# HGRN2 / RG-LRU diffusion step: latent pieces scaled chunk by chunk on VectorE, shifted while they are split, and most lx and v low parts on POOL

## The chip, the cores and the metric

The kernel runs on the 8 cores of one Trainium2 chip. Every core computes its own share of the tokens and keeps for itself what it needs of the others' tokens, so the cores exchange nothing while they run. The time is the device time in microseconds (us) of the slowest core. Each core has TensorE (PE, matrix products), VectorE (DVE), ScalarE (ACT), GpSimd (POOL) and SyncE (SP, which issues most DMAs). A profile shows one execution on one core, here core 7, the slowest.

## What is computed

One layer of a backbone on 256 context tokens and 1024 latent tokens, 1024 channels, fp32:

```python
h = rms_norm(x, norm1_gain) * (1.0 + sc1) + sh1            # sc1, sh1 from silu(cond) @ w_ada
hq, hf, hi, hgate, lx, lg = split(h @ w_in)
o = hgrn2(silu(hq), log(lb + (1 - lb) * sigmoid(hf)), hi)  # both directions, 4 heads
xc = dwconv_centred(lx, conv_w, conv_b)
h_lru = rglru_scan(xc, ...)                                # a = exp(-8 r softplus(-lam)), both directions
mix = concat(rms_norm(o) * silu(hgate), h_lru * gelu(lg)) @ w_out
x = x + g1 * mix
y = rms_norm(x + g2 * (square(relu(modulated(x) @ w_ff1)) @ w_ff2))
```

The change touches the first line, the splitting of the weights of lx and v, and the order of the work around them.

## The kernel before

**Exact products.** TensorE multiplies in a reduced format. Where full precision is wanted, both operands are split: hi is the operand rounded (a Copy on ScalarE into an fp32r tile), lo = operand - hi. `exact_product` (L190) issues three matmuls, hi by lo, lo by hi, hi by hi (L192 to L194). `w_hi` and `w_lo` hold three planes of 1024 columns; `PLACE` says which plane a weight tile takes and which product must be over before. `hi(n)` (L913, ScalarE) and `lo(n)` (L1470 on VectorE, L1288 on POOL) split the n-th tile of `SPLITS`: 0 to 7 are lx 0, lx 1, v 0, lx 2, v 1, lx 3, v 2, v 3, then the f tiles. The weights come through the ring `w_raw` of three tiles: SyncE loads tile n of `STREAM` when tile n - 3 is consumed, and a split tile is consumed by its `lo`.

**Head.** The input lies in three pieces (`PIECES`): p = 0 is the context with halo columns (296 columns per channel block), p = 1 and 2 are the halves of the latent tokens (512 columns each). For each piece: add positions (VectorE, L1420 and L1425), square (ScalarE, L889), `sums(p)` (TensorE, L463), root (ScalarE, L896), `invert_root(p)` (VectorE, L1430), `spread(p)` (TensorE, L473, puts 1/rms on all partitions of a bank), and `normalize(p)` (VectorE, L1437), which multiplies all 8 channel blocks by it. The modulation comes in four chunks of two channel blocks: `ada` (TensorE, L493, 8 steps), `rows` (ScalarE, L904), `turn` (TensorE, L502), `first_modulation` (VectorE, L1447 and L1450, gives `mod` and the amplitude `amp1`). Then `modulate` on both engines: one channel block of each chunk and piece gets amplitude and shift on ScalarE (L926), the other on VectorE (L1487); ScalarE makes hi of both blocks (L934), VectorE lo (L1498), in place over x. POOL copies the core's own columns before that (`copy_own`, L1270). TensorE's `lx_chunk` multiplies lx 0 and lx 1 with each chunk as it comes. `LX01` orders the six (piece, tile) pairs; `ada` and `turn` of the next chunk stand between them.

**Behind the head.** VectorE splits lx 2, computes `small_series` (18 dependent steps on 20 columns, from two small ScalarE activations at L1083 and L1084; the decays of the RG-LRU need it), and then, for each of four channel tiles t, `convolve(t)` (L1510 to L1529), `inputs(t)` (L1536 to L1541), `join(t)` (L1546) and `scans(t)` (L1554 to L1583), whose last step writes `lru_h`. For each t TensorE multiplies the gates (L572) and ScalarE makes `gates_out(t)` (L976), `decays(t)` (L988 to L992) and `gap_root(t)` (L996). `gates_out(t)` waits for `lru_h` of t - 1, because it reuses its tiles. TensorE meanwhile works through `v(half, i)`, each followed by an `ada` step of a later modulation, which needs the next weight tile. Then come q, the f tiles with the HGRN2 chain, the output projection and the MLP. Each engine executes its list in order.

## Time and profile before

| | us |
|---|---|
| median of 3 runs (lowest, highest) | 576.76 (576.12, 577.33) |
| profiled execution: its time, its span on core 7 | 578.16, 576.6 |
| spans of the eight cores | 570.1 to 576.6 |
| PE busy (share of the span) | 507.4 (88%) |
| DVE busy | 353.4 (61%) |
| ACT busy | 245.4 (43%) |
| POOL busy | 76.7 (13%) |

In rows of a timeline the first number is the start in us from the span's start, the second how long it lasted, then engine, line and operation, what is written and read, the count of instructions merged into the row, and in brackets the idle time ahead of it with what ended it. Two instructions in a row of one engine overlap by some 0.1 us in these records, so a row's length is a little over the distance to the next start. Rows of a group have a count, the busy time and the mean in ns of one. A wait is given in total, with how often and the longest.

### The profile page before, as it was taken

How to read it: one execution, taken by the hardware profiler on the slowest of the kernel's cores; microseconds unless marked ns; L12 is line 12 of the kernel's file. 1: busy time of each engine (PE TensorE's matmuls, PEld its weight loads, DVE VectorE, ACT ScalarE, POOL GpSimd, SP SyncE). 2: the span in 40 equal slices, each digit the busy share in tenths (PEclk: the TensorE clock that was granted, in tenths of full speed). 3: DMA queues.
4: the chain of work that ended last, by engine and by line, in shares of the span. 5: the costliest groups of instructions: out<-in, count | busy, mean ns of one | idle time of the engine just before them, and what ended most of it. 6: DMA issues, size and time to landing. Idle time of an engine off the chain costs nothing.

```text
span 576.6 us, 11362 instructions; the slowest of 8 cores (570.1 to 576.6 us)
## 1 busy us (share of the span) xinstructions
PE 507.4 (88%) x3758; PEld 430.3 (75%) x3758; DVE 353.4 (61%) x986; ACT 245.4 (43%) x476; POOL 76.7 (13%) x132
## 2 busy tenths in 40 slices
PE   1365997989999998799998989989899999999994
PEld 1254776778887878678886868779899999966662
DVE  2577668986968742706676674697544333656554
ACT  2334763472946539344344322452212122455532
POOL 0001110000000000142223010051003333300003
PEclk9978998998999999999998998999999999999998
DMA  8999003124531443663420320265996787878601
GB/s 229 333 335 305 13 21 135 38 78 152 147 115 52 148 147 125 180 209 111 147 76 34 111 73 1 78 234 163 341 319 199 233 246 241 232 245 271 233 1 48
DMA packets 26809, 92.23 MB, mean 160 GB/s; under 512 B 3328, under 2 KB 4864, under 8 KB 25600
## 3 DMA queue, kind: packets, MB, share of 16 engines
q1 hardware_dynamic: 25024, 87.59, 47.7%
q10 hardware_dynamic: 1728, 3.92, 2.1%
q8 instruction: 32, 0.52, 0.4%
q14 instruction: 25, 0.20, 0.1%
HBM read 90.57 MB, written 0.92 MB: 159 GB/s over the span
## 4 chain that ended last, share of the span: by engine, by line
PE 63%; DVE 13%; ACT 8%; issue 7%; DMA 6%; POOL 1%; DVEq 1%; ACTq 0%; SPq 0%; POOLq 0%
PE bank L823 12%; PE bank L192 11%; PE bank L193 10%; PE bank L194 10%; PE bank L493 3%; DMA x_lat_raw<-in_x_lat 3%; PE bank L851 3%; PE bank L789 2%; PE bank L559 2%; DMA w_raw<-in_w 2%; PE bank L572 2%; DVE decay L1618 1%; PE bank L616 1%; PE bank L594 1%; PE bank L813 1%
## 5 line engine op out<-in xcount | busy, mean ns | idle before, releaser
L823 PE MATMUL bank<-h,w_late 128*128 128x162 f32 x512 | 70.9, 300 | 0.0
L823 PEld LDWEIGHTS bank<-h,w_late 128*128 128x128 f32 x512 | 70.7, 189 | 0.0
L192 PE MATMUL bank<-h_lat_hi,w_lo 128*128 128x512 f32 x160 | 65.3, 408 | 4.1 <-DVE x_lat_raw L1437 2.9
L193 PE MATMUL bank<-h_lat_lo,w_hi 128*128 128x512 f32 x160 | 62.9, 393 | 0.0
L194 PE MATMUL bank<-h_lat_hi,w_hi 128*128 128x512 f32 x160 | 62.8, 393 | 0.0
L1898 DVE TENSOR_TENSOR w_lo<-w_late,w_hi 128x1024 fp32r<-128x1024 f32 x32 | 39.1, 1225 | 27.6 <-ACT w_hi L1241 27.6
L1241 ACT ACTIVATE w_hi<-w_late 128x1024 fp32r<-128x1024 f32 x32 | 34.0, 1061 | 25.8 <-PE bank L194 25.7
L1529 DVE SCALAR_TENSOR_TENSOR xc<-lx_padded,vecs_sb,xc 128x128 f32<-128x128 f32 (+2 forms) x160 | 43.5, 347 | 1.7
L1288 POOL TENSOR_TENSOR w_lo<-w_raw,w_hi 128x1024 fp32r<-128x1024 f32 x8 | 19.1, 2384 | 190.7 <-ACT w_hi L913 190.5
L559 PE MATMUL bank<-h_own,w_raw 128*128 128x160 f32 x256 | 37.7, 301 | 6.1 <-DMA w_raw<-in_w 2.5
L559 PEld LDWEIGHTS bank<-h_own,w_raw 128*128 128x128 f32 x256 | 35.2, 190 | 7.6 <-issue 7.6
L192 PEld LDWEIGHTS bank<-h_lat_hi,w_lo 128*128 128x128 f32 x160 | 30.6, 191 | 12.1 <-issue 6.4
L192 PE MATMUL bank<-w_hi,h_lat_lo 128*128 128x256 f32 x128 | 39.0, 305 | 0.0
L193 PE MATMUL bank<-w_lo,h_lat_hi 128*128 128x256 f32 x128 | 36.9, 288 | 0.0
L194 PE MATMUL bank<-w_hi,h_lat_hi 128*128 128x256 f32 x128 | 36.8, 287 | 0.0
L194 PEld LDWEIGHTS bank<-h_lat_hi,w_hi 128*128 128x128 f32 x160 | 30.4, 190 | 6.7
L193 PEld LDWEIGHTS bank<-h_lat_lo,w_hi 128*128 128x128 f32 x160 | 30.5, 191 | 5.3
L192 PE MATMUL bank<-h_ctx_hi,w_lo 128*128 128x296 f32 (+2 forms) x96 | 29.4, 306 | 3.7 <-DVE w_lo L1470 3.0
L1245 ACT ACTIVATE ff_ctx<-z 128x32 f32<-128x32 f32 x32 | 7.3, 230 | 53.2 <-DVE z L1912 53.2
L1907 DVE TENSOR_TENSOR z<-bank,rstd 128x160 f32<-128x160 f32 x32 | 10.4, 324 | 30.1 <-POOL ff_lo L1339 26.8
L192 PEld LDWEIGHTS bank<-w_hi,h_lat_lo 128*128 128x128 f32 x128 | 25.1, 196 | 5.0 <-issue 5.0
L194 PE MATMUL bank<-h_ctx_hi,w_hi 128*128 128x296 f32 (+2 forms) x96 | 28.6, 298 | 0.0
(236 smaller groups left out, 1115.8 us busy)
## 6 DMA issues: line engine op xcount, KB each, us to landing
w_late<-in_w SPq DMA_DIRECT2D x72, 512.0 KB, 4.9
w_raw<-in_w SPq DMA_DIRECT2D x64, 512.0 KB, 4.4
mod_w<-in_w_mod SPq DMA_DIRECT2D x8, 1024.0 KB, 18.1
x_lat_raw<-in_x_lat SPq DMA_DIRECT2D x2, 2048.0 KB, 21.2
lru_w_sb<-in_lru_w ACTq DMA_DIRECT2D x4, 640.0 KB, 5.0
x_ctx_raw<-in_x_ctx SPq DMA_DIRECT2D x1, 1184.0 KB, 8.1
pos_cols_sb<-in_pos_cols SPq DMA_DIRECT2D x1, 640.0 KB, 11.1
x_own_sb<-in_x_own SPq DMA_DIRECT2D x1, 640.0 KB, 5.4
```

Source lines behind the costliest of these rows:

```text
L192: nc.tensor.matmul(out, w_lo, x_hi, start=start, stop=False)
L193: nc.tensor.matmul(out, w_hi, x_lo, start=False, stop=False)
L194: return nc.tensor.matmul(out, w_hi, x_hi, start=False, stop=stop)
L493: ins = mm(bank[32 * j:32 * j + cond.shape[-1], 0:w], cond[:, k, :], weights[:, w * j:w * (j + 1)], start=k == 0, stop=k == KT - 1)
L559: ins = mm(g.bank[bk.bank(tile)][:, 0:OWN], g.raw_tile(tile)[:, k * P:(k + 1) * P], g.h_own[:, k, :], start=k == 0, stop=k == KT - 1)
L572: ins = mm(g.bank[bk.bank(name)][:, at:at + n], g.lru_w[:, 2 * r + ax, :], g.xc[t % 2][:, c0:c0 + n], start=True, stop=True)
L823: ins = mm(g.bank[bk.bank(("ff1", m))][:, 0:OWN + 2], g.late[:, n % LATE_RING, k * P:(k + 1) * P], g.h2[:, k, :], start=k == 0, stop=k == ...
L851: ins = mm(g.bank[bk.bank(("ff2", 2))][NC * q:NC * (q + 1), 0:FF2_CTX], g.ff_ctx[:, i, :], g.late[:, n % LATE_RING, FF2_CTX * q:FF2_CTX * ...
L1241: do(g.w_hi[:, j % 3, :], g.late[:, n % LATE_RING, :], ACT.Copy).then_inc(g.ff2_hi, 1)
L1288: g.nc.gpsimd.tensor_tensor(g.w_lo[:, s, :], g.raw_tile(tile), g.w_hi[:, s, :].bitcast(F32), ALU.subtract).then_inc(g.lo_ready, 1)
L1529: link("conv", stt(out, lx, w, out, ALU.mult, ALU.add))
L1898: tt(g.w_lo[:, j % 3, :], g.late[:, (KT + FF_BLOCKS + j) % LATE_RING, :], g.w_hi[:, j % 3, :].bitcast(F32), ALU.subtract).then_inc(g.ff2_l ...
```

## The change

Latent pieces are no longer normalized in one pass. ScalarE copies the spread 1/rms from the bank into a new SBUF tile `rstd_wide` (`widen`), VectorE multiplies each channel block of a chunk by amplitude and `rstd_wide` in one instruction (`scale_latent`), ScalarE makes hi with the shift as its bias (`shift_latent`), and VectorE makes lo as (x + shift) - hi (`low_latent`). POOL adds the shift to the core's own latent columns (`own_latent`). The context piece keeps its path: `normalize_context`, `modulate_context`, `low_context` and `own_context` do for it what `normalize(0)`, `modulate`, `low_parts` and `copy_own` did. lx 2 moves ahead of v 0 in the weight stream and takes the plane that nothing holds, `hi(2)` stands in chunk 2, and `lo(1)` to `lo(7)` are on POOL; only `lo(0)` stays on VectorE. The root of piece 1 is inverted between the two position sums of piece 2, `ada` of chunk 0 is cut in two around `spread(1)`, `spread(2)` comes after the first two products, the two small activations stand in chunk 1, and the first six steps of `small_series` stand ahead of chunk 3; the other twelve are `small_softplus`.

```diff
...
-STREAM = ([("lx", 0), ("lx", 1), ("v", 0), ("lx", 2), ("v", 1), ("lx", 3)] + ada_part(2) + [("v", 2), ("v", 3)]
+STREAM = ([("lx", 0), ("lx", 1), ("lx", 2), ("v", 0), ("v", 1), ("lx", 3)] + ada_part(2) + [("v", 2), ("v", 3)]
...
-PLACE = {("lx", 0): (0, None), ("lx", 1): (2, None), ("v", 0): (1, None), ("lx", 2): (0, ("lx", 0, 2)),
-         ("v", 1): (2, ("lx", 1, 2)), ("lx", 3): (0, ("lx", 2, 2)), ("v", 2): (1, ("v", 0, 9)), ("v", 3): (2, ("v", 0, 9)),
-         ("f", 0): (0, ("lx", 3, 2)), ("f", 1): (1, ("v", 1, 9)), ("f", 2): (2, ("v", 1, 9)), ("f", 3): (0, ("f", 0, 1)),
-         ("f", 4): (1, ("f", 0, 4)), ("f", 5): (2, ("f", 1, 1)), ("f", 6): (0, ("f", 1, 4)), ("f", 7): (1, ("f", 2, 1))}
-V_PAIR_PLACE = 1
+PLACE = {("lx", 0): (0, None), ("lx", 1): (2, None), ("lx", 2): (1, None), ("v", 0): (0, ("lx", 0, 2)),
+         ("v", 1): (2, ("lx", 1, 2)), ("lx", 3): (1, ("lx", 2, 2)), ("v", 2): (0, ("v", 0, 9)), ("v", 3): (2, ("v", 0, 9)),
+         ("f", 0): (1, ("lx", 3, 2)), ("f", 1): (0, ("v", 1, 9)), ("f", 2): (2, ("v", 1, 9)), ("f", 3): (1, ("f", 0, 1)),
+         ("f", 4): (0, ("f", 0, 4)), ("f", 5): (2, ("f", 1, 1)), ("f", 6): (1, ("f", 1, 4)), ("f", 7): (0, ("f", 2, 1))}
+V_PAIR = slice(0, 3, 2)
...
+        self.rstd_wide = at("rstd_wide", [P, 2, HALF_L], self.v_at + 8 * KB)
...
+    pe.wait_ge(g.cond_ready, 3)
+    for k in range(HALF_K):
+        ada(ADA_PARTS[0], k)
     spread(1)
-    pe.wait_ge(g.cond_ready, 3)
-    for k in range(KT):
+    for k in range(HALF_K, KT):
         ada(ADA_PARTS[0], k)
     sums(2)
     turn(ADA_PARTS[0])
-    spread(2)
     for chunk in range(CHUNKS):
         for i, (p, t) in enumerate(LX01 if chunk < CHUNKS - 1 else sorted(LX01, key=lambda unit: unit[1])):
             lx_chunk(chunk, p, t)
+            if chunk == 0 and i == 1:
+                spread(2)
             if chunk < CHUNKS - 1:
-                if i == 1:
+                if i == (1 if chunk else 2):
                     for k in range(KT):
                         ada(ADA_PARTS[chunk + 1], k)
-                if i == 2:
+                if i == (2 if chunk else 3):
                     turn(ADA_PARTS[chunk + 1])
...
+    def widen(p):
+        name = ("spread", p)
+        bk.wait_full(act, name)
+        bk.read(do(g.rstd_wide[:, p - 1, :], g.bank[bk.bank(name)][:, :], ACT.Copy), name)
...
+    def shift_latent(chunk, p):
+        r, c0, n = PIECES[p]
+        act.wait_ge(g.scaled, 2 * chunk + p)
+        for k in range(CK * chunk, CK * (chunk + 1)):
+            ins = do(g.h_hi[r][:, k, c0:c0 + n], g.x[r][:, k, c0:c0 + n], ACT.Identity, bias=g.m_(k, 1))
+            if k % 2:
+                ins.then_inc(g.hi_made, 1)
...
-    square(2, (7, upper), (8, lower))
+    square(2, (7, upper))
+    square(2, (8, lower))
+    widen(1)
     rows(ADA_PARTS[0])
+    hi(0)
+    hi(1)
     root(2)
-    hi(0)
-    modulate(0, 0)
-    hi(1)
-    modulate(0, 1)
-    modulate(0, 2)
+    modulate_context(0)
+    shift_latent(0, 1)
+    widen(2)
+    shift_latent(0, 2)
     rows(ADA_PARTS[1])
-    act.wait_ge(g.small_dve, 3)
-    do(g.small[:, 0, :], g.small[:, 5, :], ACT.Sigmoid).then_inc(g.small_act, 1)
-    do(g.small[:, 7, :], g.small[:, 6, :], ACT.Exp, scale=-1.0).then_inc(g.small_act, 1)
     for chunk in range(1, CHUNKS):
-        for p in range(3):
-            modulate(chunk, p)
+        modulate_context(chunk)
+        for p in (1, 2):
+            shift_latent(chunk, p)
+        if chunk == 1:
+            act.wait_ge(g.small_dve, 3)
+            do(g.small[:, 0, :], g.small[:, 5, :], ACT.Sigmoid).then_inc(g.small_act, 1)
+            do(g.small[:, 7, :], g.small[:, 6, :], ACT.Exp, scale=-1.0).then_inc(g.small_act, 1)
+        if chunk == 2:
+            hi(2)
         if chunk < CHUNKS - 1:
             rows(ADA_PARTS[chunk + 1])
...
     gates_out(0)
+    hi(5)
     decays(0)
-    hi(5)
...
+    def own_latent(chunk):
+        pool.wait_ge(g.scaled, 2 * chunk + 1)
+        for k in range(CK * chunk, CK * (chunk + 1)):
+            ins = g.nc.gpsimd.tensor_scalar(g.h_own[:, k, 0:NL], g.x["L"][:, k, SLOTS * NL:HALF_L], g.m_(k, 1), None, ALU.add)
+        ins.then_inc(g.own_copied, 1)
...
-    for chunk in range(CHUNKS):
-        copy_own(chunk)
+    own_context(0)
+    lo(1)
+    own_latent(0)
+    for chunk in range(1, CHUNKS):
+        own_context(chunk)
+        own_latent(chunk)
+        if chunk == 2:
+            lo(2)
     first_f = SPLITS.index(("f", 0))
+    for n in range(3, first_f):
+        lo(n)
...
+        if p == 2:
+            invert_root(1)
...
+    def scale_latent(chunk, p):
         r, c0, n = PIECES[p]
-        name = ("spread", p)
-        bk.wait_full(dve, name)
-        x = g.x[r][:, :, c0:c0 + n]
-        bk.read(tt(x, x, g.bank[bk.bank(name)][:, 0:n].unsqueeze(1).broadcast_to([P, KT, n]), ALU.mult), name)
+        dve.wait_ge(g.amp_ready, chunk + 1)
+        bk.wait_read(dve, ("spread", p))
+        for k in range(CK * chunk, CK * (chunk + 1)):
+            x = g.x[r][:, k, c0:c0 + n]
+            ins = stt(x, x, g.amp1[:, k, 1:2], g.rstd_wide[:, p - 1, :], ALU.mult, ALU.mult)
+        ins.then_inc(g.scaled, 1)
...
+    def low_latent(chunk, p):
         r, c0, n = PIECES[p]
-        if p < 2:
-            dve.wait_ge(g.own_copied, 2 * chunk + p + 1)
-        for i in range(CK // 2):
-            dve.wait_ge(g.hi_made, CK // 2 * (3 * chunk + p) + i + 1)
-            k = CK * chunk + 2 * i
-            part = (slice(None), slice(k, k + 2), slice(c0, c0 + n))
-            tt(g.h_lo[r][part], g.x[r][part], g.h_hi[r][part].bitcast(F32), ALU.subtract).then_inc(g.lo_made, 1)
+        if p == 1:
+            dve.wait_ge(g.own_copied, 2 * chunk + 2)
+        for k in range(CK * chunk, CK * (chunk + 1)):
+            if k % 2 == 0:
+                dve.wait_ge(g.hi_made, CK // 2 * (3 * chunk + p) + k % CK // 2 + 1)
+            part = (slice(None), k, slice(c0, c0 + n))
+            ins = stt(g.h_lo[r][part], g.x[r][part], g.m_(k, 1), g.h_hi[r][part].bitcast(F32), ALU.add, ALU.subtract)
+            if k % 2:
+                ins.then_inc(g.lo_made, 1)
...
     add_positions(1)
-    normalize(0)
+    normalize_context()
     add_positions(2)
-    invert_root(1)
-    normalize(1)
     first_modulation(0)
-    modulate(0, 0)
+    modulate_context(0)
     lo(0)
+    scale_latent(0, 1)
+    low_context(0)
     invert_root(2)
-    low_parts(0, 0)
-    lo(1)
-    modulate(0, 1)
-    low_parts(0, 1)
-    normalize(2)
-    modulate(0, 2)
-    low_parts(0, 2)
+    low_latent(0, 1)
+    scale_latent(0, 2)
+    low_latent(0, 2)
     for chunk in range(1, CHUNKS):
         first_modulation(chunk)
-        modulate(chunk, 0)
-        modulate(chunk, 1)
-        low_parts(chunk, 0)
-        modulate(chunk, 2)
-        low_parts(chunk, 1)
-        low_parts(chunk, 2)
-    lo(2)
-    small_series()
-    lo(3)
+        modulate_context(chunk)
+        scale_latent(chunk, 1)
+        low_context(chunk)
+        scale_latent(chunk, 2)
+        low_latent(chunk, 1)
+        low_latent(chunk, 2)
+        if chunk == 2:
+            small_series()
+    small_softplus()
     convolve(0)
-    lo(4)
     convolve(1)
-    lo(5)
     inputs(0)
     join(0)
     scans(0)
     convolve(2)
     inputs(1)
     join(1)
-    lo(6)
-    lo(7)
     scans(1)
     modulation(2)
     convolve(3)
...
```

VectorE, from chunk 2's latent scaling of piece 2 to chunk 3. Before (`x_lat_raw` is x, `h_lat_lo` its low part):

```order
L1487 TENSOR_SCALAR x_lat_raw<-x_lat_raw,amp_50,mod 128x512
L1498 TENSOR_TENSOR h_lat_lo<-x_lat_raw,h_lat_hi 128x2x512 x2
L1447 TENSOR_TENSOR mod<-bank,vecs_sb 128x4 x2
L1450 SCALAR_TENSOR_TENSOR amp_50<-mod,vecs_sb 128x4
L1481 TENSOR_TENSOR x_ctx_raw<-x_ctx_raw,amp_50 128x2x20
L1483 TENSOR_TENSOR x_ctx_raw<-x_ctx_raw,mod 128x2x20
L1487 TENSOR_SCALAR x_ctx_raw<-x_ctx_raw,amp_50,mod 128x276
```

After:

```order
L1479 SCALAR_TENSOR_TENSOR x_lat_raw<-x_lat_raw,amp_50,rstd_wide 128x512 x2
L1547 SCALAR_TENSOR_TENSOR h_lat_lo<-x_lat_raw,mod,h_lat_hi 128x512 x4
L1420 TENSOR_SCALAR small<-small 128x20
L1421 TENSOR_SCALAR small<-small 128x20
L1423 TENSOR_SCALAR small<-small 128x20
L1424 RECIPROCAL small<-small 128x20
L1425 TENSOR_TENSOR small<-small 128x20
L1426 TENSOR_TENSOR small<-small 128x20
L1490 TENSOR_TENSOR mod<-bank,vecs_sb 128x4 x2
```

The wide affine and the normalizing are replaced by four-fold 512-column work, and six small steps stand between two chunks.

POOL, with what each row waits for. Before, its copies of the core's own columns in chunks 2 and 3 and the first f tiles' `w_lo`:

```order
L1270 COPY h_own<-x_ctx_raw 128x2x32 [waits affine,affine2]
L1270 COPY h_own<-x_lat_raw 128x2x128 [waits affine,affine2]
L1270 COPY h_own<-x_ctx_raw 128x2x32 [waits affine,affine2]
L1270 COPY h_own<-x_lat_raw 128x2x128 [waits affine,affine2]
L1288 TENSOR_TENSOR w_lo<-w_raw,w_hi 128x1024 [waits hi_ready,lo_ready] x4
```

After, from its first work on, chunk 0 and the beginning of chunk 1:

```order
L1285 COPY h_own<-x_ctx_raw 128x2x32 [waits affine,affine2]
L1309 TENSOR_TENSOR w_lo<-w_raw,w_hi 128x1024 [waits hi_ready,lo_ready]
L1290 TENSOR_SCALAR h_own<-x_lat_raw,mod 128x128 [waits scaled]
L1290 TENSOR_SCALAR h_own<-x_lat_raw,mod 128x128
L1285 COPY h_own<-x_ctx_raw 128x2x32 [waits affine,affine2]
```

Seven further `w_lo` come ahead of the f tiles: the one shown in chunk 0, one behind `own_latent` of chunk 2, five behind chunk 3.

ScalarE, from chunk 0's last piece (before) and chunk 1's first (after) to the rows of chunk 2. Before:

```order
L934 ACTIVATE h_lat_hi<-x_lat_raw 128x2x512 [waits affine,affine2]
L904 ACTIVATE mod_rows<-bank 128x128 [waits ada_used,rows_turned]
L1083 ACTIVATE small<-small 128x20 [waits small_dve]
L1084 ACTIVATE small<-small 128x20
L926 ACTIVATE x_ctx_raw<-x_ctx_raw,mod,amp_50 128x276 [waits bank_free0,amp_ready,mod_ready]
L934 ACTIVATE h_ctx_hi<-x_ctx_raw 128x592 [waits affine,halo_scaled,affine2]
```

After:

```order
L943 ACTIVATE h_lat_hi<-x_lat_raw,mod 128x512 [waits scaled]
L943 ACTIVATE h_lat_hi<-x_lat_raw,mod 128x512
L943 ACTIVATE h_lat_hi<-x_lat_raw,mod 128x512 [waits scaled]
L943 ACTIVATE h_lat_hi<-x_lat_raw,mod 128x512
L1101 ACTIVATE small<-small 128x20 [waits small_dve]
L1102 ACTIVATE small<-small 128x20
L908 ACTIVATE mod_rows<-bank 128x128 [waits ada_used,rows_turned]
```

The two small activations moved from behind `rows` of chunk 1 to ahead of `rows` of chunk 2.

## Rows read from the trace of the kernel before

**Rows 1.** TensorE's waits from 93 to 240 us: in total, times, longest.
```profile
PE bank L493 <- DMA w_raw<-in_w: 3.1, 1, 3.1
...
PE bank L192 <- DVE w_lo L1470: 3.0, 1, 3.0
```

**Rows 2.** Timeline of VectorE, head: start, us, instruction, count, idle before.
```profile
42.27 0.23 DVE L1447 TENSOR_TENSOR mod<-bank,vecs_sb 128x4 f32<-128x4 f32 x2 [1.36 <-PE bank L502]
...
44.12 1.22 DVE L1470 TENSOR_TENSOR w_lo<-w_raw,w_hi 128x1024 fp32r<-128x1024 f32 x1
...
50.81 4.42 DVE L1437 TENSOR_TENSOR x_lat_raw<-x_lat_raw,bank 128x4096 f32<-128x4096 f32 x1
...
58.59 0.22 DVE L1447 TENSOR_TENSOR mod<-bank,vecs_sb 128x4 f32<-128x4 f32 x2
```

**Rows 3.** Timeline of TensorE, head.
```profile
39.72 2.18 PE L463 MATMUL bank<-squares,ones 128*32 128x128 f32 x64
...
46.34 1.39 PE L473 MATMUL bank<-rstd,spread 128*128 128x128 f32 x8 [4.18 <-DVE rstd L1430]
...
47.38 0.59 PE L192 MATMUL bank<-h_ctx_hi,w_lo 128*128 128x296 f32 x1
...
50.58 1.96 PE L493 MATMUL bank<-mod_w,cond_wide 128*32 128x128 f32 x64
```

**Rows 4.** Timeline of VectorE, chunks 2 and 3 and the RG-LRU tiles.
```profile
68.57 0.23 DVE L1447 TENSOR_TENSOR mod<-bank,vecs_sb 128x4 f32<-128x4 f32 x2 [1.43 <-PE bank L502]
...
77.89 0.23 DVE L1447 TENSOR_TENSOR mod<-bank,vecs_sb 128x4 f32<-128x4 f32 x2 [1.87 <-PE bank L502]
...
84.13 1.23 DVE L1498 TENSOR_TENSOR h_lat_lo<-x_lat_raw,h_lat_hi 128x1024 fp32r<-128x1024 f32 x1 [0.69 <-ACT h_lat_hi L934]
...
93.39 0.23 DVE L1510 TENSOR_TENSOR lx_padded<-halo,halo_mask_sb 128x4 f32<-128x4 f32 x2
...
124.42 1.23 DVE L1470 TENSOR_TENSOR w_lo<-w_raw,w_hi 128x1024 fp32r<-128x1024 f32 x1 [0.81 <-ACT w_hi L913]
...
127.19 1.65 DVE L1541 SCALAR_TENSOR_TENSOR lx_padded<-lx_padded,r 128x1440 f32<-128x1440 f32 x1
...
142.12 0.32 DVE L1583 TENSOR_TENSOR lru_h<-r 128x160 f32<-128x160 f32 x1
...
167.47 2.35 DVE L1470 TENSOR_TENSOR w_lo<-w_raw,w_hi 128x1024 fp32r<-128x1024 f32 x2
...
178.30 0.32 DVE L1583 TENSOR_TENSOR lru_h<-r 128x160 f32<-128x160 f32 x1
```

**Rows 5.** Timeline of ScalarE: squares, table load, gates of tiles 1 and 2.
```profile
33.42 1.91 ACT L889 ACTIVATE squares<-x_lat_raw 128x2048 f32<-128x2048 f32 x1 [0.29 <-DVE x_lat_raw L1425]
...
57.53 1.28 ACT L1083 ACT_TABLE_LOAD   x1
...
144.66 1.28 ACT L976 ACT_TABLE_LOAD   x1 [1.16 <-PE bank L572]
...
178.75 1.28 ACT L976 ACT_TABLE_LOAD   x1 [1.76 <-DVE lru_h L1583]
```

**Rows 6.** Groups by form over the span: count, busy us, mean ns.
```profile
L1288 POOL TENSOR_TENSOR w_lo<-w_raw,w_hi 128x1024 fp32r<-128x1024 f32 x8 | 19.1, 2384 | 190.7 <-ACT w_hi L913 190.5
...
L1529 DVE SCALAR_TENSOR_TENSOR xc<-lx_padded,vecs_sb,xc 128x512 f32<-128x512 f32 x16 | 12.0, 748 | 0.0
...
L926 ACT ACTIVATE x_lat_raw<-x_lat_raw,mod,amp 128x512 f32<-128x512 f32 x8 | 6.4, 803 | 5.8 <-DVE x_lat_raw L1437 5.8
```

**Rows 7.** Timelines of VectorE and POOL where a POOL w_lo runs.
```profile
137.98 0.66 DVE L1554 TENSOR_TENSOR_SCAN r<-dec,tiny,ig 128x128 f32<-128x128 f32 x2
...
238.39 2.71 DVE L1554 TENSOR_TENSOR_SCAN r<-dec,tiny,ig 128x128 f32<-128x128 f32 x2
...
238.64 2.38 POOL L1288 TENSOR_TENSOR w_lo<-w_raw,w_hi 128x1024 fp32r<-128x1024 f32 x1 [156.85 <-ACT w_hi L913]
...
299.01 2.48 DVE L1609 TENSOR_SCALAR f<-f,small 128x32 f32<-128x32 f32 x1
```

83 lines of the change are left out of this document (42 added, 41 removed).

## The prediction

> **What bounds the kernel now.** I read four views. The page first, whose busy shares stand in the table above: TensorE works for nearly nine tenths of the span, which suggests that each of its stalls is worth its length. Then TensorE's waits from the last projection chunk to the forget gates: two long ones, 3.1 us for a weight tile and 3.0 us for a w_lo tile [rows 1]. The change goes for both. The third view, VectorE's own timeline, says that they are not what sets the end. From 85.4 us on VectorE runs nearly without a gap: the small series, lo(2), lo(3), two convolutions with lo(4) between, lo(5) (at 84.13, 93.39, 124.42, 127.19) [rows 4], and the recurrences of lru_h that end at 142.4 and 178.6 [rows 4]. ScalarE starts the gates of tile 2 at 178.75, 0.1 us after the second, and waited for it [rows 5]; TensorE waits for ScalarE there. So the chain to follow is: head, VectorE through two tiles of the RG-LRU, then TensorE and the rest, which shifts as a block. The gates of tile 1 waited for TensorE, with 1.2 us to spare against VectorE (at 144.66, after 1.16 of waiting) [rows 5].
>
> I use five marks. D1, D2, D3: VectorE begins chunk 1, 2, 3 (mod<-bank), before at 58.59, 68.57, 77.89 [rows 2, 4]. U: the gap product of tile 0, 127.19. S1, S2: lru_h of tiles 0 and 1 done, 142.4 and 178.6 [rows 4].
>
> **Unit costs.** A w_lo on POOL takes 2.38 us [rows 6]. On VectorE it takes 1.22 (at 44.12) [rows 2], and two in a row 2.35 (at 167.47) [rows 4], so 1.15 from start to start. The new VectorE instruction, scalar_tensor_tensor over 512 columns, stands in the trace only in the convolution: 0.75 us [rows 6]. The 1024-wide subtraction at 84.13 takes 1.23 [rows 4], so half of it is 0.61; I take 0.65 start to start, between those ends. So a latent piece costs VectorE 4 x 0.65 = 2.6 where it had a 0.54 affine and a 1.23 subtraction, but normalize, 4.42 for one piece (at 50.81) [rows 2], is gone twice. ScalarE's shift is an Identity over 512 columns, 0.80 [rows 6], 1.5 a pair with the overlap of two in a row. POOL's new own_latent: two tensor_scalar of 128 columns, not in the trace; by its columns a w_lo of 1024 [rows 6] gives 0.3 for 128, and a fixed part could double it; I take 0.55, near the upper end.
>
> **What decides: a POOL w_lo stops VectorE.** At 238.64 POOL started a w_lo; two scans of VectorE that take 0.66 together at 137.98 took 2.71 [rows 7]. At 299.01 a tensor_scalar over no more than 32 columns took 2.48, beside another w_lo. POOL gets in between two VectorE instructions, and VectorE then stands for all of the 2.4 us. Seven w_lo move, lo(1) to lo(7), and each lands beside work for which VectorE is already awaited. Taking 1.15 from VectorE thus gives it 2.38 of standing. The bounds of this cost are 0 (no meeting) and 2.38; rows 7 put it at the upper end, and the forecast takes 2.38.
>
> The Trainium skill, "SBUF — State Buffer", section "Who interferes with whom", says that a VectorE instruction with two SBUF inputs contends with a GpSimd instruction that reads SBUF and the later one blocks fully, and that one with at most one SBUF input outside the two-port modes does not. This speaks against the change twice: normalize read its factor from a bank, the new product reads rstd_wide from SBUF. Rows 7 agree with the stop; that normalize would have passed beside POOL no run here shows. By it the five w_lo beside convolutions and scans cost as I count them.
>
> **Head, to D1.** Inverting the root of piece 1 ahead of the low positions lets spread(1) and the sums of piece 2 start earlier. The last squares of piece 2 end at 35.3 now (at 33.42) [rows 5]; they come one reciprocal (about 0.95) later, 36.3. Half of the sums (2.18 in all (at 39.72) [rows 3]) is done by then if spread(1) and the first half of the modulation sums are through, so they end between 37.4 and 38.4; I take 37.8, where it is 41.9 now. First modulation at 38.35 instead of 42.27 [rows 2]; lo(0) follows 1.85 later as now (42.27 to 44.12), at 40.2. It ends at 41.35. Now POOL: its copy, 0.2, then lo(1), whose inputs are there. VectorE gets 0.65 of scale_latent in, stands 2.38, does the other 0.65 and the context low part 0.75: 46.0. TensorE starts its projections at 46.1 (47.38 now [rows 3]). The two context pieces took 3.2 from 47.38 to the modulation sums at 50.58 [rows 3]; I take 3.0 for them: 49.1. spread(2), 1.39 (at 46.34) [rows 3]: 50.4. widen(2) 0.6, scaling 1.3, shift 1.5, low part 1.3, and four handovers of 0.1: **D1 = 55.5, 3.1 earlier**. normalize(2) with its 4.4 is what leaves this path.
>
> **Chunk 1, D1 to D2 (9.98 now).** Affine of the context until +1.4, scaling with POOL's copy between 1.5, context low part 0.75, scaling of piece 2 with two own_latent between 2.4: +6.15. ScalarE: shift until +7.75. Then the Sigmoid and Exp of the small constants with two table loads: two loads of 1.28 (at 57.53) [rows 5] and 0.4, 2.95. In the new order they stand ahead of rows(2), which TensorE's turn(2) waits for: rows until +11.0, turn 0.4: **11.45, so 1.5 more**. Before, they stood behind rows(1), with only chunk 1's context behind them. TensorE idles some 2 us there.
>
> **Chunk 2, D2 to D3 (9.32 now).** The same until VectorE ends its last low part at +9.1, but hi(2) made w_hi ready at +8.8, so POOL's lo(2) takes the next 2.38. Behind it wait six instructions of small_series, now ahead of chunk 3, at 0.29 each (85.36 to 93.39 holds eighteen of them and two w_lo with their waits [rows 4]: 8.03 - 2.3 - 0.5 over 18): 1.75. **13.3, so 4.0 more.** If instructions on 20 columns were not stopped, this is 10.9, 1.6 more.
>
> **D3 to U (49.3 now).** Low parts end at +9.1 (+7.5 now); the twelve small instructions left 3.5; two convolutions 28.9 (93.39 to 124.42 less 1.3 for lo(4) and 0.8 of waiting [rows 4]), three POOL w_lo, lo(3), lo(4), lo(5), each in this stretch: 7.1; two products and waits 1.8: **50.4, 1.1 more**. Off VectorE: lo(2) to lo(5), 4.6, their waits, and the six small instructions. TensorE would start lx 2 at about D3 + 14 = 94.3 (93.73 now) without the 3.0 wait, and no longer waits 3.1 for the tile behind lo(5), but then waits for the convolution. Both stalls were cover for VectorE: they go, and the time does not.
>
> **S1 to S2 (36.2 now).** ScalarE can take the gates of tile 1 at once, 1.2 earlier. But lo(6) and lo(7) now stop VectorE for 2 x 2.38 in the scans where they cost 2.35 (at 167.47) [rows 4]. 36.2 - 1.2 + 2.4 = 37.4, **1.3 more** with the handovers. The later w_lo were on POOL already.
>
> **Sum.** -3.1 + 1.5 + 4.0 + 1.1 + 1.3 = +4.8 us. The profiled execution has a span of 576.6 us and took 578.16, 1.4 above the median of the runs, 576.76. The sum is made inside that span, so it would read 581.4, and I add it to the median: **581.6 us**. The terms that could be off: own_latent and the 0.65 (two pairs a piece) by 0.5 a chunk, the small series by 2.4, the head by 1.5: 577.8 to 584.0 for this case.
>
> **Rivals.**
> *No mutual stop* (a faster result). If w_lo on POOL ran beside VectorE: D1 would be 2.4 earlier, 53.1, chunk 1 would take 11.45 - 1.4 = 10.05 (own_latent and the copy pass), chunk 2 13.3 - 2.4 - 1.4 = 9.5: D3 = 72.7, 5.2 before now. TensorE then becomes the bound: it starts lx 2 5.2 earlier, and both stalls go, 6.2: 565. For it: POOL and VectorE seldom meet in the trace. Against it: the stretched instructions [rows 7]. Chance 0.08.
> *TensorE is the bound after all.* If VectorE's delay is absorbed, the time is TensorE's: chunk 3 ends at 94.3, 3.6 later than the 90.7 at which the 3.0 wait began, and both stalls leave, 6.2 [rows 1]: 574.2. It decides if lru_h ends before TensorE reaches the gates. Against it: the row at 178.75 waits for lru_h already now [rows 5]. Chance 0.10.
> *Two of the terms are less.* The small instructions slip past POOL (2.4 less) and rows(2) or the head is 2 us better than costed: 577.2, between 574.5 and 579. Chance 0.17.
> *The change doesn't shorten the head at all*, D1 as now because the weights of chunk 0 land late: 584.7. Chance 0.05.
>
> **Chances.** My forecast 0.60. A measurement of this kernel can tell 0.2%, 1.2 us, from no change. Faster by more than that 0.23 (the first two rivals, 0.18, and 0.05 of the third), within 0.12 (0.10 of the third, 0.02 of the forecast), slower 0.65. The range reaches from 575.0 to 585.0 and leaves out the first two rivals.
>
> **What would show it.** Right: VectorE instructions of 2.4 to 3 us beside each POOL w_lo in the head and convolutions; TensorE starting near 46; mod rows of chunk 2 behind two table loads; D3 near 80; lru_h of tile 0 near 146 and of tile 1 near 183; no TensorE wait for w_lo of lx 2. Wrong: w_lo on POOL and two-input VectorE work overlapping at normal lengths, D3 before 77, or gates of tile 2 that wait for TensorE.

## The result and the profile after

The changed kernel takes 583.5 to 584.5 us, the kernel before 576.1 to 577.3: the ratio is 1.0124 (1.0107 to 1.0142), 7.2 us or 1.2% slower. The predicted 581.6 has the sign and two thirds of the size. Two runs of the changed kernel, 605.5 and 620.0, were disturbed (one die at a lower granted clock); ratios here and below leave such runs out.

The profiled run took 584.49 us with a span of 582.9, on core 1, where the profile of before was of core 7. The cores begin their work at slightly different times after their first instruction, so below I compare lengths between marks rather than times. D0 is VectorE's first mod<-bank, J1 and J2 are VectorE's joins of tiles 1 and 2 (ig<-ig,lx_padded), U1 and U2 their gap products, S3 and S4 lru_h of tiles 2 and 3. The lengths are means of cores 1, 5 and 7; x is VectorE's first add of positions to latent columns.

| stretch | forecast of the difference | before | after | difference |
|---|---|---|---|---|
| x to D1 | -3.1 | 36.5 | 34.5 | -2.0 (core 7 alone -2.95) |
| D1 to D2 | +1.5 | 9.98 | 10.10 | +0.1 |
| D2 to D3 | +4.0 | 9.32 | 12.26 | +2.9 |
| D3 to U | +1.1 | 49.3 | 50.5 | +1.2 |
| S1 to S2 | +1.3 | 35.7 | 38.2 | +2.5 (core 7 +2.0) |
| S2 to S3 | 0 | 32.2 | 33.6 | +1.4 |
| S3 to S4 | 0 | 32.4 | 32.6 | +0.1 |
| sum | +4.8 | | | +6.2 |

In the mean of all eight cores, x to S4 is 6.4 longer and the stretch from S4 to the end 0.7. For those 0.7 no run here shows a cause; the granted clock of the cores is 0.970 to 0.976, where it was 0.976 to 0.987, which goes the same way, but it was not separated. Two groups of instructions by line and shape (after; busy time, mean ns of one, the idle time before them and its releasers; before, POOL made eight w_lo of 2384 ns [rows 6]):

```profile
L1309 POOL TENSOR_TENSOR w_lo<-w_raw,w_hi 128x1024 fp32r<-128x1024 f32 x15 | 37.8, 2518 | 182.9 <-ACT w_hi L917 182.6
...
L1547 DVE SCALAR_TENSOR_TENSOR h_lat_lo<-x_lat_raw,mod,h_lat_hi 128x512 fp32r<-128x512 f32 x16 | 13.2, 882 | 3.8 <-POOL h_own L1290 2.3 <-ACT h_lat_hi L943 1.5
```

Fifteen w_lo on POOL now, each 134 ns longer in the mean. TensorE's share of the span is 88% in both. VectorE in the head, then POOL beside it (timeline of after: start, length, engine and line, operation, count, idle before with its releaser):

```profile
38.58 0.23 DVE L1490 TENSOR_TENSOR mod<-bank,vecs_sb 128x4 f32<-128x4 f32 x2 [3.60 <-PE bank L504]
...
41.25 3.49 DVE L1479 SCALAR_TENSOR_TENSOR x_lat_raw<-x_lat_raw,amp,rstd_wide 128x512 f32<-128x512 f32 x2
44.66 0.76 DVE L1536 TENSOR_TENSOR h_ctx_lo<-x_ctx_raw,h_ctx_hi 128x592 fp32r<-128x592 f32 x1
...
54.40 1.41 DVE L1547 SCALAR_TENSOR_TENSOR h_lat_lo<-x_lat_raw,mod,h_lat_hi 128x512 fp32r<-128x512 f32 x2 [1.53 <-ACT h_lat_hi L943]
56.91 0.23 DVE L1490 TENSOR_TENSOR mod<-bank,vecs_sb 128x4 f32<-128x4 f32 x2 [1.10 <-PE bank L504]
...
41.48 2.71 POOL L1309 TENSOR_TENSOR w_lo<-w_raw,w_hi 128x1024 fp32r<-128x1024 f32 x1
```

The first modulation is at 38.58, forecast 38.35. lo(1) on POOL starts 0.2 us into scale_latent, and two VectorE instructions that take 1.41 elsewhere take 3.49. The context's low parts end at 45.4, forecast 46.0. The latent low parts of chunk 0 end at 55.8, but D1 comes at 56.91, behind another 1.1 of waiting for TensorE's turn. VectorE's chunks 1 to 3 and the start of the first convolution (timeline of after):

```profile
67.00 0.23 DVE L1490 TENSOR_TENSOR mod<-bank,vecs_sb 128x4 f32<-128x4 f32 x2 [1.83 <-PE bank L504]
...
72.53 4.89 DVE L1547 SCALAR_TENSOR_TENSOR h_lat_lo<-x_lat_raw,mod,h_lat_hi 128x512 fp32r<-128x512 f32 x4 [0.64 <-POOL h_own L1290]
...
79.26 0.23 DVE L1490 TENSOR_TENSOR mod<-bank,vecs_sb 128x4 f32<-128x4 f32 x2 [0.17 <-DVE small L1426]
...
92.84 6.84 DVE L1578 TENSOR_SCALAR xc<-lx_padded,vecs_sb 128x128 f32<-128x128 f32 x10
```

The mod rows are D2 and D3. Chunk 2 holds the stop that the prediction put there: four low parts take 4.89 where chunk 1's take 2.74, and the small series follows before D3. The first taps of the convolution, ten tensor_scalar, take 6.84 where the second convolution's ten take 2.65. POOL's rows for the same stretch:

```profile
74.47 2.40 POOL L1309 TENSOR_TENSOR w_lo<-w_raw,w_hi 128x1024 fp32r<-128x1024 f32 x1 [2.12 <-ACT w_hi L917]
...
93.31 2.40 POOL L1309 TENSOR_TENSOR w_lo<-w_raw,w_hi 128x1024 fp32r<-128x1024 f32 x1 [8.70 <-ACT w_hi L917]
96.88 2.71 POOL L1309 TENSOR_TENSOR w_lo<-w_raw,w_hi 128x1024 fp32r<-128x1024 f32 x1 [1.16 <-ACT w_hi L917]
120.20 2.40 POOL L1309 TENSOR_TENSOR w_lo<-w_raw,w_hi 128x1024 fp32r<-128x1024 f32 x1 [20.61 <-ACT w_hi L917]
```

74.47 lies in the low parts, 93.31 and 96.88 in the first taps, 120.20 in the second convolution. The rest of VectorE's chain to lru_h of tile 2 (timeline of after):

```profile
99.79 11.17 DVE L1580 SCALAR_TENSOR_TENSOR xc<-lx_padded,vecs_sb,xc 128x128 f32<-128x128 f32 x40
...
114.61 13.32 DVE L1580 SCALAR_TENSOR_TENSOR xc<-lx_padded,vecs_sb,xc 128x128 f32<-128x128 f32 x40
...
129.89 1.65 DVE L1592 SCALAR_TENSOR_TENSOR lx_padded<-lx_padded,r 128x1440 f32<-128x1440 f32 x1
...
161.95 1.65 DVE L1592 SCALAR_TENSOR_TENSOR lx_padded<-lx_padded,r 128x1440 f32<-128x1440 f32 x1
168.81 1.66 DVE L1597 TENSOR_TENSOR ig<-ig,lx_padded 128x1440 f32<-128x1440 f32 x1 [5.21 <-ACT lx_padded L1007]
...
170.84 2.97 DVE L1605 TENSOR_TENSOR_SCAN r<-dec,vecs_sb,ig 128x512 f32<-128x512 f32 x1
173.74 2.54 DVE L1605 TENSOR_TENSOR_SCAN r<-dec,ig 128x128 f32<-128x128 f32 x1
...
200.22 1.65 DVE L1592 SCALAR_TENSOR_TENSOR lx_padded<-lx_padded,r 128x1440 f32<-128x1440 f32 x1
206.22 1.66 DVE L1597 TENSOR_TENSOR ig<-ig,lx_padded 128x1440 f32<-128x1440 f32 x1 [4.35 <-ACT lx_padded L1007]
```

The forty multiply-add taps at 99.79 pass alone in 11.17; those at 114.61 take 13.32 with lo(5) inside. At 170.84 the first scans of tile 1 stand beside lo(6) and lo(7), 2.97 and 2.54 where the same two of tile 2 take 1.27 and 0.40. And there is a wait that the prediction lacks: join 1 is 6.9 us behind its product on all eight cores, join 2 6.0, while before join 1 was 5.3 to 7.0 behind (6.6 on core 7) and join 2 4.6. ScalarE's rows say why (timeline of after, then one row of before, core 7):

```profile
63.24 1.28 ACT L1101 ACT_TABLE_LOAD   x1
...
66.19 0.26 ACT L908 ACTIVATE mod_rows<-bank 128x128 f32<-128x128 f32 x1
...
202.95 0.38 ACT L971 ACTIVATE v_tok<-bank 128x256 f32<-128x256 f32 x1 [3.22 <-PE bank L194]
203.35 1.28 ACT L1007 ACT_TABLE_LOAD   x1
...
197.31 1.28 ACT L996 ACT_TABLE_LOAD   x1 [0.15 <-DVE lx_padded L1541]
```

At 63.24 begins the first of two table loads ahead of rows(2), as forecast. At 203.35 the root of the gap of tile 2 starts 1.5 us after the end of the gap product, since it stands in ScalarE's order behind the fifth v product of half 1, which TensorE delivered at 202.95. Before, at 197.31, the same root had waited 0.15 for VectorE's product and so was in time. TensorE's waits from 93 to 240 us (total, times, longest):

```profile
PE bank L573 <- ACT r L987: 5.8, 2, 3.0
PE bank L573 <- DVE xc L1580: 2.2, 1, 2.2
```

The two waits of [rows 1] are gone. In their place TensorE waits for VectorE's convolution and for ScalarE's reads of the gates.

### The profile page after: what moved, and what is told of

It reads as the page before. It is cut to its first block, busy times and chain, and to the rows that moved or that the text cites. A ratio compares the mean times of both kernels' runs of the same rounds, so it can differ in the third digit from the quotient of the medians.

```text
span 582.9 us, 11378 instructions; the slowest of 8 cores (577.3 to 582.9 us)
## 1 busy us (share of the span) xinstructions
PE 510.5 (88%) x3758; PEld 431.9 (74%) x3758; DVE 358.5 (62%) x993; ACT 243.2 (42%) x478; POOL 102.1 (18%) x143
## 4 chain that ended last, share of the span: by engine, by line
PE 58%; DVE 20%; ACT 7%; issue 6%; DMA 5%; POOL 2%; DVEq 1%; SPq 0%; ACTq 0%; POOLq 0%
PE bank L827 12%; PE bank L192 10%; PE bank L193 8%; PE bank L194 8%; DVE xc L1580 4%; DMA x_lat_raw<-in_x_lat 3%; PE bank L855 3%; PE bank L495 3%; PE bank L793 2%; DVE r L1605 2%; PE bank L560 2%; DVE xc L1578 2%; DMA w_raw<-in_w 1%; DVE x_lat_raw L1479 1%; PE bank L573 1%
## 5 line engine op out<-in xcount | busy, mean ns | idle before, releaser
L1309 POOL TENSOR_TENSOR w_lo<-w_raw,w_hi 128x1024 fp32r<-128x1024 f32 x15 | 37.8, 2518 | 182.9 <-ACT w_hi L917 182.6
L1580 DVE SCALAR_TENSOR_TENSOR xc<-lx_padded,vecs_sb,xc 128x128 f32<-128x128 f32 (+2 forms) x160 | 45.6, 358 | 1.7
L560 PEld LDWEIGHTS bank<-h_own,w_raw 128*128 128x128 f32 x256 | 35.2, 190 | 7.4 <-issue 7.2
L573 PE MATMUL bank<-xc,lru_w_sb 128*128 128x160 f32 (+2 forms) x96 | 24.8, 418 | 8.0 <-ACT r L987 5.8
L192 PEld LDWEIGHTS bank<-h_ctx_hi,w_lo 128*128 128x128 f32 x96 | 18.7, 195 | 14.3 <-issue 14.1
```

The costliest lines, as they stand in the source:

```text
L192: nc.tensor.matmul(out, w_lo, x_hi, start=start, stop=False)
L560: ins = mm(g.bank[bk.bank(tile)][:, 0:OWN], g.raw_tile(tile)[:, k * P:(k + 1) * P], g.h_own[:, k, :], start=k == 0, stop=k == KT - 1)
L573: ins = mm(g.bank[bk.bank(name)][:, at:at + n], g.lru_w[:, 2 * r + ax, :], g.xc[t % 2][:, c0:c0 + n], start=True, stop=True)
L1309: g.nc.gpsimd.tensor_tensor(g.w_lo[:, s, :], g.raw_tile(tile), g.w_hi[:, s, :].bitcast(F32), ALU.subtract).then_inc(g.lo_ready, 1)
L1580: link("conv", stt(out, lx, w, out, ALU.mult, ALU.add))
```

## The experiments

Theory: a w_lo on POOL stops VectorE for nearly its whole length, and VectorE's chain decides the time up to S4. Rivals: TensorE's new order in the head made the loss; or the place of the w_lo doesn't matter.

**All of the moved w_lo back on VectorE.** Everything else stays changed.

```diff
 gpsimd_program:
-    lo(1)
-        if chunk == 2:
-            lo(2)
-    for n in range(3, first_f):
-        lo(n)
 vector_program:
     invert_root(2)
+    lo(1)
...
+    lo(2)
     small_softplus()
+    lo(3)
     convolve(0)
+    lo(4)
     convolve(1)
+    lo(5)
...
     join(1)
+    lo(6)
+    lo(7)
     scans(1)
```

> The changed kernel with lo(1) to lo(7) back on VectorE, at their places of the kernel before; scaling, shift, slots and everything else stay changed. Stop theory (a w_lo on GpSimd, 2.4 us, stops VectorE for its whole length, on VectorE it costs 1.15): scale_latent(0,1) 3.5 -> 1.3 against 1.15 added, the low parts of chunk 2 4.9 -> 2.5, the convolutions lose 6.4 of stop and take 3.5 to 4.6 of w_lo, the scans of tile 1 lose 3.8 and take 2.3. U (the gap product of tile 0) comes at 123.5 instead of 129.9, the third lru_h at about 206 instead of 216.9, the run takes 573.5 us (571.5 to 577), less than the kernel before. Rival, that TensorE's order in the head (lx 2 in the first slots, the ada matmuls late) made the loss: 583 to 585, U stays within 1 us of 129.9. Rival, that GpSimd's place costs nothing and the seven w_lo only load VectorE: 587 to 592.

Measured: 573.26 us, ratio to before 0.9923 (0.9899 to 0.9948), as forecast; both rivals are out. The rest of the change is worth about 3.9 us, and the seven w_lo on POOL cost about 11: in the mean of eight cores 8.8 from x to S4 and 1.4 behind S4. VectorE's marks on core 5 (timeline):

```profile
48.95 1.41 DVE L1474 SCALAR_TENSOR_TENSOR x_lat_raw<-x_lat_raw,amp,rstd_wide 128x512 f32<-128x512 f32 x2 [3.67 <-ACT rstd_wide L922]
...
55.89 0.23 DVE L1485 TENSOR_TENSOR mod<-bank,vecs_sb 128x4 f32<-128x4 f32 x2 [2.57 <-PE bank L504]
...
65.99 0.23 DVE L1485 TENSOR_TENSOR mod<-bank,vecs_sb 128x4 f32<-128x4 f32 x2 [1.84 <-PE bank L504]
...
76.11 0.23 DVE L1485 TENSOR_TENSOR mod<-bank,vecs_sb 128x4 f32<-128x4 f32 x2 [0.17 <-DVE small L1421]
...
123.80 1.65 DVE L1587 SCALAR_TENSOR_TENSOR lx_padded<-lx_padded,r 128x1440 f32<-128x1440 f32 x1
```

From D1 on the lengths are 10.1, 10.1 and 47.7, against 10.1, 12.3 and 50.5 in the changed kernel: 2.1 us come back in chunk 2, 2.8 from D3 to U, 2.7 from S1 to S2 and 1.0 from S2 to S3. But in this run nothing comes back ahead of D1: D0 to D1 is 18.2 here in the mean of the three cores and 18.1 with lo(1) on POOL. TensorE on core 5, where it is 18.6, shows what D1 waits for:

```profile
42.17 0.58 PE L192 MATMUL bank<-h_ctx_hi,w_lo 128*128 128x296 f32 x1 [5.03 <-DVE h_ctx_lo L1531]
...
49.10 0.76 PE L192 MATMUL bank<-h_lat_hi,w_lo 128*128 128x512 f32 x1 [1.25 <-ACT rstd_wide L922]
...
55.51 0.27 PE L504 MATMUL bank<-ident_sb,mod_rows 128*128 128x128 f32 x1
```

TensorE starts 4.9 us behind D0 instead of 7.0, and works at the lower of its two levels: the granted clock is 0.50 (1.2 GHz) from 42 to 52 us, behind a stretch of 5.0 in which it did nothing, and 1.00 (2.4 GHz) from 54 on. It makes the context products and spread(2), waits 1.25 for ScalarE's widening, and makes the latent and the ada products and the turn at 55.51. VectorE sits idle 3.67 and 2.57 us in between. So D1 is set by the exchange between TensorE and ScalarE.

It does not follow that lo(1) on POOL costs nothing at D1. In this run five of the eight cores stay at the clock of 0.50 for some 10 us behind TensorE's start, and there D0 to D1 is 18.5 to 18.7. On the other three the clock is back after 6 us, and it is 17.2. In the changed kernel the clock is back after 3.0 to 5.4 us, and D0 to D1 is 17.7 to 18.6. Four later runs below have lo(1) on VectorE too (the roots ahead, rows(2) first, and the two repeats): on 29 of their 32 cores D0 to D1 is 16.2 to 17.2, on three it is 18.5 to 18.7. In the mean of eight cores their D1 comes 33.2 to 33.6 behind x, against 34.7 in this run and 34.4 to 35.2 in the five runs with lo(1) on POOL. In the second series alone it is 33.2 and 33.6 against 34.4 and 35.2. So lo(1) on POOL costs about 1 us at D1, not its 2.4.

**The kernel before, with lo(2) to lo(7) moved to POOL and nothing else.**

```diff
 gpsimd_program:
         copy_own(chunk)
     first_f = SPLITS.index(("f", 0))
+    for n in range(2, first_f):
+        lo(n)
 vector_program: lo(2) to lo(7) removed
```

> The kernel before with one part of the change alone: lo(2) to lo(7) taken from VectorE to GpSimd, behind its six copies of h_own. Stop theory: six times 2.4 - 1.15 = +7.5 us on VectorE's chain, less what falls into its idle stretches (lo(2) beside chunk 3 of the modulation or the small series, lo(7) maybe in the wait ahead of join 1), so +4 to +7.5, 580.8 to 584.3 us, likeliest 583. Rival, that GpSimd's work lies beside VectorE's and frees it: six times 1.15 = -6.9, 570 to 572. Rival, that the loss of the change came from the head alone: 576 to 578.

Measured: ratio 1.0212 (1.0127 to 1.0296), a wide interval; the quickest run took 587.44. The direction is as forecast, the size is missed: x to S4 is 10.8 us longer in the mean of eight cores. D3 to U took 50.6, +1.3, but S1 to S2 took 43.3 on core 5 and 39.4 on core 1 (34.9 and 36.0 before). Rows of core 5: POOL, TensorE's waits, ScalarE:

```profile
128.11 2.92 POOL L1288 TENSOR_TENSOR w_lo<-w_raw,w_hi 128x1024 fp32r<-128x1024 f32 x1 [34.55 <-ACT w_hi L913]
...
PE bank L572 <- DVE xc L1531: 6.1, 1, 6.1
PE bank L493 <- DMA w_raw<-in_w: 3.9, 1, 3.9
...
149.92 1.28 ACT L976 ACT_TABLE_LOAD   x1 [1.15 <-PE bank L572]
```

New is the wait of 6.1 for VectorE's xc, which all eight cores have and none had before: TensorE's gate products of tile 0 end 42.2 behind D3 on core 5, where they ended at 36.9. In the kernel before, hi(5) stands behind decays(0) on ScalarE, which follow those gates, and lo(5) on POOL then ends 54.5 behind D3, where VectorE had it done 47.8 behind on the same core. The granted clock is 0.50 over 135 to 140 us, and the gates of tile 1 start at 149.92 instead of 142.19. The wait for the weight tile itself is hardly a longer one: 1.7 to 4.0 over the eight cores, and 1.7 to 3.5 before. The changed kernel has hi(5) ahead of decays(0), lo(5) done 43.3 behind D3 on core 5, and no wait for that tile. How much of the excess belongs to the late gates, to this order and to the clock stays open; none was run by itself.

**Three w_lo twice.** In the changed kernel, lo(3), lo(4) and lo(5) are preceded by a second instruction of the kind under test.

```diff
 def lo(n):  # gpsimd_program
+        if n in (3, 4, 5):
+            g.nc.gpsimd.tensor_tensor(g.w_lo[:, s, :], g.raw_tile(tile), g.w_hi[:, s, :].bitcast(F32), ALU.subtract).then_inc(g.extra, 1)
+            pool.wait_ge(g.extra, n - 2)
         g.nc.gpsimd.tensor_tensor(g.w_lo[:, s, :], g.raw_tile(tile), ...
```

> The changed kernel with lo(3), lo(4) and lo(5) each computed twice on GpSimd (the same tensor_tensor, the same output). Stop theory: three more stops of 2.4 us in the two convolutions, U at 129.9 + 7.2 = 137.1 (135.5 to 137.5), the run 584.1 + 7.2 = 591.3 us (589 to 593). Rival, no stop or one of a part of the length: GpSimd has the time (18% busy) and the first v tile is wanted by TensorE only some 30 us later, so 584 to 585.5 and U within 0.5 of 129.9.

Measured: D3 to U is 57.3 in the mean of the three cores against 50.5: +6.8 us, 2.3 for each. The ratio to before is 1.0356 (1.0300 to 1.0412), more than forecast; but this time, 596 to 600 us, was set by cores whose granted clock was 0.92 and says little. Cores 4 to 7, at 0.96, span 585.9 to 589.3 in the profiled run, where after has 578.7 to 580.7: 7 to 9 us more, where 7.2 was forecast. The taps of the two convolutions on core 5 (VectorE):

```profile
91.93 11.10 DVE L1581 TENSOR_SCALAR xc<-lx_padded,vecs_sb 128x128 f32<-128x128 f32 x10
...
117.97 15.57 DVE L1583 SCALAR_TENSOR_TENSOR xc<-lx_padded,vecs_sb,xc 128x128 f32<-128x128 f32 x40
```

Ten taps: 11.10 with four w_lo, 6.84 with two, 2.65 with none. Forty: 15.57, 13.32, 11.17. So 2.1 to 2.25 us of stop for a w_lo of 2.4.

**A copy, and a memset, in the same place.**

```diff
-            g.nc.gpsimd.tensor_tensor(g.w_lo[:, s, :], g.raw_tile(tile), g.w_hi[:, s, :].bitcast(F32), ALU.subtract)
+            g.nc.gpsimd.tensor_copy(g.w_lo[:, s, :], g.raw_tile(tile))
```

> As the kernel with the three w_lo computed twice, but the added instruction is a copy of w_raw (one input from SBUF, the same 1024 columns and output), ahead of each of lo(3), lo(4) and lo(5). If every read of SBUF by GpSimd stops VectorE: +3 times the copy's length (about 1.4 to 2.4 us each), 588 to 591. If only an instruction with two inputs from SBUF does: 584 to 585, U within 0.5 of 129.9, and VectorE's multiply-add of 0.28 us (17 to 40 in a row) keeps its mean in the copy's window. I take the second at 0.6.

Measured: a miss. D3 to U is 53.0 on core 5, +2.4 us, 0.8 for each copy of 1.04; the ratio is 1.0143 (1.0073 to 1.0213). Core 5, VectorE's taps and POOL's copy:

```profile
112.68 14.12 DVE L1583 SCALAR_TENSOR_TENSOR xc<-lx_padded,vecs_sb,xc 128x128 f32<-128x128 f32 x40
...
119.06 1.04 POOL L1310 CAST w_lo<-w_raw 128x1024 fp32r<-128x1024 f32 x1 [21.87 <-ACT w_hi L917]
```

The forty taps take 14.12: 0.80 more than with the w_lo alone (over eight cores 13.9 to 14.2, against 13.1 to 13.3). One input on POOL's side is enough. The profiled run, 584.36, barely shows it: of the 2.4 us at U 1.5 vanish in the wait ahead of join 1, 5.3 behind its product here, since TensorE's tenth v product sets it; at S4 0.9 are left.

```diff
-            g.nc.gpsimd.tensor_copy(g.w_lo[:, s, :], g.raw_tile(tile))
+            g.nc.gpsimd.memset(g.w_lo[:, s, :].bitcast(F32), 0.0)
```

> As the kernel with a copy ahead of lo(3), lo(4) and lo(5), but the added instruction is a memset of the same 1024 columns of w_lo: GpSimd writes SBUF and reads nothing. The copy (1.04 us each) had made U 2.4 us later, and conv 1's taps of 13.32 us 14.12 us long, so a single input is enough for a stop. If it is the reading that stops VectorE: U as in the changed kernel (91.3 us behind the first modulation, within 0.5), the taps of conv 1 at 13.3, the run at 583.5 to 585.5. If every GpSimd instruction on SBUF stops it: U 2 to 3 us later, taps at 14.1. I take the first at 0.6.

Measured in a second series of runs, in which TensorE's granted clock was lower in all kernels (0.93 to 0.96; the kernel before takes 594 us there); from here on times are compared by their ratio alone. The changed kernel itself was not run again, so a ratio set beside its 1.0124 is a comparison of two series. Ratio here 1.0132 (1.0098 to 1.0166). Core 5:

```profile
91.23 7.85 DVE L1581 TENSOR_SCALAR xc<-lx_padded,vecs_sb 128x128 f32<-128x128 f32 x10
...
114.01 13.32 DVE L1583 SCALAR_TENSOR_TENSOR xc<-lx_padded,vecs_sb,xc 128x128 f32<-128x128 f32 x40
...
118.70 0.95 POOL L1310 MEMSET w_lo<- 128x1024 f32 x1 [19.70 <-ACT w_hi L917]
```

Forty multiply-adds with two inputs: 13.32, the memset of 0.95 inside costs them nothing (13.3 on all eight cores). The ten tensor_scalar at 91.23: 7.85 against 6.84, so two memsets cost these 1.0, and D3 to U is 51.5 instead of 50.5 in the mean of three cores. This part was not forecast. It is POOL's reading that stops a two-input instruction; a single-input tensor_scalar is held up by a write as well, by half the memset's length.

**The roots of the gap ahead of v_out,** first on the kernel with all w_lo on VectorE, then on the changed kernel, then on the kernel before.

```diff
 scalar_program:
+        if i == 8:
+            gap_root(1)
...
-    gap_root(1)
     hi(6)
...
-        if i == 4:
+        if i == 3:
             gap_root(2)
```

> The kernel with lo(1) to lo(7) on VectorE, and ScalarE's roots of the gap moved ahead of v_out: gap_root(1) ahead of v_out(0,9), gap_root(2) ahead of v_out(1,4). There the join of tile 1 came 6.4 us behind its gap product, where 4.6 is what tile 0 and 2 took, because the root stood behind TensorE's tenth v product. If this order costs what the wait shows: join 1 at 4.6 behind the product, everything behind it 1.3 to 1.8 us earlier, 573.3 - 1.6 = 571.7 us (570.5 to 572.7). If TensorE or the wait for hi(6), hi(7) is next in line at once: 573 to 574.

> The changed kernel with the same two moves of gap_root alone, all w_lo as the change has them. There join 1 came 6.9 us behind its gap product and join 2 6.0 us, against 4.6: so join 1 2.2 earlier, join 2 another 1.4, the run 584.1 - 3.6 = 580.5 us (579 to 582). This would show that the step of +1.4 between the second and the third lru_h, which I had not forecast, is the root of tile 2 standing behind a v product that TensorE makes late. If that step has another cause (TensorE waiting for ScalarE's reads of the gates): join 2 stays 6 us behind, 582 to 584.

> The kernel before with the two moves of gap_root alone. Join 1 came 6.6, 6.5 and 5.3 us behind its gap product on three cores, join 2 4.6. So 0.7 to 2.0 us earlier from join 1 on, ratio to the kernel before 0.9965 to 0.999 (574.7 to 576.2 us on the first chip). If TensorE, and not VectorE's chain, is what the following tiles wait for: 0.999 to 1.001.

Measured on the changed kernel: ratio 1.0057 (1.0039 to 1.0076) where it had 1.0124 in the first series: 0.67%, 3.9 us, are back, with 3.6 forecast. VectorE on core 5 (gap product, join, twice):

```profile
158.28 1.65 DVE L1593 SCALAR_TENSOR_TENSOR lx_padded<-lx_padded,r 128x1440 f32<-128x1440 f32 x1
162.88 1.66 DVE L1598 TENSOR_TENSOR ig<-ig,lx_padded 128x1440 f32<-128x1440 f32 x1 [2.95 <-ACT lx_padded L1007]
...
194.29 1.65 DVE L1593 SCALAR_TENSOR_TENSOR lx_padded<-lx_padded,r 128x1440 f32<-128x1440 f32 x1
198.89 1.66 DVE L1598 TENSOR_TENSOR ig<-ig,lx_padded 128x1440 f32<-128x1440 f32 x1 [2.95 <-ACT lx_padded L1007]
```

Both joins come 4.60 behind the product, S1 to S2 is 35.9 (38.2) and S2 to S3 32.2 (33.6). So the unforecast step is ScalarE's order: a root that VectorE waits for stood behind an output of TensorE. The run with the memsets is of the same series and has the roots where they were: there join 1 comes 8.1 behind its product and join 2 4.6. Its S1 to S3 is 71.6, the changed kernel's 71.7, and 68.1 with the roots moved. So the order costs 3.5, but which of the two joins bears it differs from run to run. With w_lo on VectorE the join was also 4.6 behind its product and D1 to J1 1.4 shorter, but the gain of 1.6 us that was forecast is not seen: the ratio was 0.9939 (0.9920 to 0.9958), not told apart from 0.9923 in the first series. On the kernel before join 1 came 4.6 behind too. Its whole time was not told apart from the kernel before, 595.3 to 598.9 against 594.9 to 596.4 us; the longest of cores 4 to 7, which had the higher clock there, spans 585.4 to 588.0, and 587.8 to 589.9 before.

**rows(2) ahead of the small activations,** on top of the last.

```diff
 scalar_program, chunk 1:
-            Sigmoid, Exp of small
         rows(ADA_PARTS[chunk + 1])
+            Sigmoid, Exp of small
```

> As the kernel with lo on VectorE and the roots moved, and with ScalarE's two small activations and their table loads behind rows(2) in place of ahead of it. In the changed kernel rows(2) began 1.86 us behind TensorE's last ada product. If the table loads are on the path: rows(2) and VectorE's chunk 2 begin 1.8 us earlier, of which 0.5 to 1.8 is kept, since ScalarE now is in a table load when chunk 2's context is ready: 571.7 - 1.1 = 570.6 us (569.5 to 571.5). If chunk 2 is set by TensorE or by the table loads at their new place as much: 571.5 to 572.5.

Measured: ratio 0.9911 (0.9895 to 0.9926). D1 to D2 is 9.2 instead of 10.1, D2 to D3 10.2 instead of 10.1. rows(2) begins 7.6 us behind D1 instead of 9.3, but TensorE turns them 0.96 after their end instead of 0.14: of the 1.7 us won there 0.9 reach D2, the rest goes to a projection unit that TensorE has begun. The run with the roots alone, of the same series, had 0.9939.

**The latent half of h_own on ScalarE,** on top of that, with two repeats on the same chip for comparison.

```diff
 shift_latent(chunk, p):  # scalar_program
+        if p == 1:
+            act.wait_ge(g.own_copied, 2 * chunk + 1)
+            for k in range(CK * chunk, CK * (chunk + 1)):
+                ins = do(g.h_own[:, k, 0:NL], g.x["L"][:, k, SLOTS * NL:HALF_L], ACT.Identity, bias=g.m_(k, 1))
+            ins.then_inc(g.own_copied, 1)
 gpsimd_program:
 own_context(chunk):
+        pool.wait_ge(g.own_copied, 2 * chunk)
...
-        own_latent(chunk)
```

> As the kernel just named, with the latent half of h_own made by ScalarE behind its shift of piece 1 in place of GpSimd (two activations of 128 columns a chunk). On GpSimd the two take 1.6 to 2.4 us together, VectorE waits 0.64 us for them in each of chunks 1 to 3, and its scale_latent and low parts stand beside them. Stop theory: 0.6 to 1.5 us less on VectorE in each of chunks 1 to 3, against 0.6 us more on ScalarE that has the time there, D1 to D3 shorter by 1.2 to 2.4 us, the run 1.5 to 3.5 us shorter than without it. If TensorE's ada products, rows and turn set D2 and D3 and not VectorE: D1 to D3 the same within 0.3, at most 0.7 gained behind D3.

> The kernel with lo(1) to lo(7) on VectorE once more, so that it stands beside the next three on one chip. Its ratio to the kernel before was 0.9923: 0.990 to 0.994 again.

> The kernel with lo on VectorE, the two roots of the gap moved ahead and rows(2) ahead of the small activations, once more. By the traces its chain is 1.5 us shorter at join 1 and 0.65 us shorter at U than that of the kernel with lo on VectorE alone, so its ratio to the kernel before lies 0.003 to 0.004 below that kernel's on the same chip: 0.988 to 0.990. If TensorE behind the last scan takes the gain back: the two ratios within 0.001 of each other.

Measured: 0.9910 (0.9864 to 0.9955), beside 0.9936 (0.9912 to 0.9960) for w_lo on VectorE alone and 0.9932 (0.9900 to 0.9963) for rows(2) first. The three can't be told apart by these intervals: neither the 1.5 to 3.5 us forecast for h_own nor the gap of 0.003 to 0.004 forecast between the two repeats is seen. In this third series, on another chip, cores 0 to 3 had the lower clock in nearly every run and set the time; the longest of cores 4 to 7 spans 581 to 583 us with rows(2) first, 580 to 585 with h_own on ScalarE, 583 to 589 with w_lo on VectorE alone, 588 to 590 before. VectorE and ScalarE on core 5 with h_own on ScalarE:

```profile
58.51 2.77 DVE L1547 SCALAR_TENSOR_TENSOR h_lat_lo<-x_lat_raw,mod,h_lat_hi 128x512 fp32r<-128x512 f32 x4 [0.18 <-ACT h_own L949]
62.72 0.23 DVE L1490 TENSOR_TENSOR mod<-bank,vecs_sb 128x4 f32<-128x4 f32 x2 [1.44 <-PE bank L504]
...
57.66 0.68 ACT L949 ACTIVATE h_own<-x_lat_raw,mod 128x128 f32<-128x128 f32 x2
...
61.10 0.28 ACT L908 ACTIVATE mod_rows<-bank 128x128 f32<-128x128 f32 x1 [1.34 <-PE bank L495]
```

VectorE no longer waits 0.64 for POOL ahead of the low parts at 58.51, but D1 to D2 stays 9.2 and D2 to D3 10.1: the rival holds there, TensorE's ada products and the small series set these marks. From D3 to U 1.0 and 1.1 us are gained on cores 5 and 7 and 0.5 on core 1, where the rival had at most 0.7.

## Why the prediction was right, and where it missed

The sign and the cause were right. That the sum came as near as it did is luck in part: chunks 1 and 2 were priced 2.5 us too high, the head, S1 to S2 and S2 to S3 3.7 too low.

- **The mechanism**, POOL's w_lo stopping VectorE, and VectorE's chain as what decides: shown. With the seven w_lo back on VectorE the time is 573.3, below both kernels. The forecast priced one at its full 2.38 of standing; the convolutions measured 2.1 to 2.25.
- **Head, -3.1: measured -2.0**, as the mean of three cores and of eight; that core 7 alone shows -2.95 is chance. D0 came 3.8 us earlier (3.9 forecast, mean of eight). The step "VectorE stands 2.38, TensorE starts at 46.1" held in itself (7.1 of waiting, start at 45.6 on core 1). What failed is the end of the path: the forecast lets D1 follow chunk 0's last low part, but D1 waits 1.1 more for TensorE's turn, and D0 to D1 takes 18.1 instead of 17.2. TensorE at half rate and its exchange with ScalarE set D1, and of the stop by lo(1) only about 1 us reaches it.
- **Chunk 1, +1.5: measured +0.1.** The two table loads stood where I put them and took their 2.95. But ScalarE's shift ended 6.3 us behind D1, not 7.75 (the terms ahead of it add up to 6.05 and not 6.15, which is the small part): the scaling of piece 2, priced at 2.4 with own_latent between, took 1.44, and it was POOL's own_latent that was slowed. And of the loads only 0.9 reach D2, as the run with rows(2) first shows.
- **Chunk 2, +4.0: +2.9.** The stop (+2.15, 12.26 against 10.11 with w_lo on VectorE) and the rest with the small series (+0.8) both came; the forecast had 2.4 and 1.6.
- **D3 to U, +1.1: +1.2.** Right in its size, but by terms that offset each other: the low parts end 8.3 behind D3 and not 9.1, the three stops cost 6.3 and not 7.1, and VectorE then waits 1.0 to 1.7 (1.40 on core 1) for the first lx_padded, which TensorE and ScalarE deliver. That wait is not in the sum.
- **S1 to S2, +1.3: +2.5 (core 7 +2.0).** The scans were stopped, for 3.8 us where the forecast had 4.8 and VectorE had spent 2.3 on the same w_lo. What failed is that join 1 did not get the 1.2 us of earlier gates: it stood behind TensorE's tenth v product.
- **S2 to S3, 0: +1.4.** Missed. I followed the stops of VectorE, and took what stands behind a late tile to shift as a block. gap_root(2) was in time before by 0.15 us and late now; with both roots moved the 1.4 are gone.
- **Behind S4, 0: +0.7**, in the mean of eight cores. Not explained.
- **Rivals.** "No mutual stop" (565) and "TensorE is the bound after all" (574.2) are out: the first by the copies and repeats, the second since U follows VectorE's stops: with three further w_lo it comes 6.8 later and x to S4 is 8.3 longer in the mean of eight cores.

The Trainium skill, "SBUF — State Buffer", section "Who interferes with whom", has the rule behind this: a VectorE instruction with two SBUF inputs contends with a GpSimd instruction that reads SBUF, not with one that only writes it. The forty taps agree on both sides: +0.80 beside a copy of 1.04, 0.00 beside a memset of 0.95. The prediction names this rule; the expectation that the copy would pass went against it.

## What to carry to other kernels

Before a subtraction is moved from VectorE to GpSimd to unload VectorE, ask what VectorE does at that moment: here 1.15 us of work taken away came back as 2.1 to 2.25 us of standing, and the seven moves together cost about 11 us in a change whose other parts gained 3.9. Read the order of the third engine as well: a root that VectorE waits for, placed behind an output of TensorE, turns a delay of either into a delay of both. Putting it first was worth 3.9 us on the changed kernel, from two series of runs, and no gain that can be told from none where the w_lo were on VectorE. A wait that disappears from the busiest engine (6.1 us of TensorE here) gives nothing while another chain ends later: TensorE's waits for VectorE's xc and ScalarE's r grew instead, from 1.3 us (core 7) to 8.0 (core 1).

## What was not expected of the hardware

A single-input copy on GpSimd stops two-input work of VectorE for 0.80 of its 1.04 us; a memset does not, but single-input tensor_scalar taps lose about 0.5 us to each memset of 1.0. The stop goes both ways: own_latent's tensor_scalar of 128 columns on POOL, priced at 0.55, took 0.60 at the shortest and 1.57 at the longest beside VectorE's scaling, and the w_lo of the head 2.71. And TensorE's granted clock enters the head: with lo(1) on VectorE TensorE starts 2.1 us earlier, and where the clock then stayed at 0.50 for some 10 us instead of 3.5 to 6.4, D0 to D1 was 18.5 to 18.7 us instead of 16.2 to 17.2.
